# Full 128 by 128 stationary operands for four small matmul groups of a hybrid decoder layer

## The chip, the cores and the metric

The kernel runs on the eight cores of one Trainium2 chip, one sequence of the batch on each core, with nothing exchanged between them. The metric is the device time of one execution in microseconds (us), taken on the slowest core.

## What is computed

One layer of a decoder with two kinds of heads side by side. The reference, cut to what matters:

```python
def hybrid_mixer(h, ...):
    proj = h @ w_in + b_in
    q_s, k_s, v_s, q_g, k_g, v_g, r_g, g_lr = split(proj)      # g_lr: 16 columns
    o_s = sliding_window_gqa(q_s, k_s, v_s, sinks)             # 8 heads, 2 kv heads, window 128, 16 meta keys
    log_g = log_sigmoid(g_lr @ w_gate_lr2 + b_gate_lr2) / 16   # 16 -> 256
    o_g = chunked_gla(q_g, k_g, v_g, log_g)                    # 4 heads, key 64, value 128
    o_g = rms_norm(o_g) * silu(r_g)
    return concat(o_s, o_g) @ w_out

def sliding_window_gqa(...):
    s_meta = q . k_meta * scale - slope * distance             # always visible
    s_band = q . k * scale - slope * distance                  # own and previous 128 tokens
    p = softmax([s_meta, s_band, sink]); o = p[:, :-1] @ v

def chunked_gla(...):                                          # per chunk
    o = (q * exp(b)) @ S + causal(q k^T decay) @ v
    S = exp(b_last) * S + (k * exp(b_last - b))^T @ v

h = LN(x_with_meta); h = LN(alpha * h + hybrid_mixer(h)); h = LN(alpha * h + swiglu(h))
```

x has 8 sequences of 4096 tokens with 1024 channels; the feed-forward layer has 2816 channels.

## The kernel before

The 4096 tokens of a core are worked in 8 blocks of 512, each of four tiles of 128 tokens. All matrix products run in bf16 but for the gates, which are fp32. Weights are cast once to bf16 by GpSimd's DMA queue during block 0, written to memory and then streamed through five buffers `WS` by SyncE's queue.

The order of the work is a list of steps (kind, block, index), written out by functions (`first_order`, `front_steps`, `tile_steps`, `end_steps`), and every engine walks through the same list and does its part of each step. So the feed-forward matmuls of one block (`gg` and `gp`, 44 "halves" of eight matmuls, then `dn`) lie between the mixer steps of the next block. The steps that matter here:

- front of a block: `k`, `vs`, `gl` (the low-rank gate projection with `WGL`, into `GLR`), `q`, `lg` (gate logits, `GLR` times `WG2`, L595), `cu` (cumulative sums of the gates, L607), `qg`, `kg`, `vg`, `rg`.
- each of four tiles, with two head groups (`sc`, index 2j and 2j+1): `sc` forms scores of the own keys (L721), of the keys of the tile before (L723) and of the 16 meta keys (L724, `KMT`); `mk`, `pv` (L737 to L740) mask and weigh the values; `kt` transposes keys of the linear heads, which ScalarE copies to `KH`; `o` forms the output of the linear heads (L679 and L681) and then the update of their state (L688, `KH` times `VG`). From the output, ScalarE takes squares, GpSimd the root, and VectorE forms the gated output `OGB` (L1103), which frees the PSUM bank that a later `sc` takes. `ot` and `op` transpose and project the tile before; VectorE adds the residual (L1130) and takes a layer norm (L938 to L952).
- PSUM banks 0 to 3 go round in turn among the mixer steps; 4 to 7 belong to the feed-forward layer, whose VectorE parts are L1135 and L1143 (to `AT`) and whose second product is L766.

L536 is the helper that issues a group of matmuls. Every engine waits by semaphores; TensorE's wait for a bank is in `bank`. The stationary operand of a matmul is the argument `lhsT`; the profile prints its rows and columns as 128*128, or, for the four groups in question, 128*16 (L724 and the group on `WGL`), 128*64 (L688) and 32*128 (L595).

Of the kernel before, what the change touches and what calls it, by code (L numbers as in the profile page):

```python
# [19 lines left out]
TB = 512  # L20
LN8 = float(np.log(0.125))
NS = 5
NWI, NWD = 9, 11

C_TRI, C_Q, C_K, C_QG, C_KG, C_GLR, C_GN, C_SINK, C_NH, C_EPS = 0, 128, 136, 138, 140, 142, 143, 144, 152, 156
NC32 = 160
B_ID, B_CUR, B_PREV, B_ONE, B_ONEM = 0, 128, 256, 384, 448
NC16 = 512
V_GLA, V_SWA, V_R = 0, 512, 640


def host_consts():
# [7 lines left out]
    c16[:, B_PREV:B_PREV + 128] = j > i  # L40
    c16[:, B_ONE:B_ONE + 64] = 1.0
    c16[0:16, B_ONEM:B_ONEM + 64] = 1.0
    c16[32, B_ONEM:B_ONEM + 64] = 1.0
    c["c16"] = c16.astype(bf)
# [13 lines left out]
    c["kbrows"] = kb.astype(bf)  # L58
    km = np.ones((4, 2, 32, 16), np.float32)
    km[0] = (np.arange(16) - 16.0)[None, None, :]  # L60
    km[2] = (1.0 - 4.0 * (np.arange(32) // 4))[None, :, None]
    c["kmrows"] = km.astype(bf)
# [182 lines left out]
def build(nblk):  # L245
# [9 lines left out]
    btok = di("btok", [1152])  # L255
    wg2 = di("wg2", [32, 256])
    w_out = di("w_out", [2, 128, 4096])
# [4 lines left out]
    kbrows = di("kbrows", [4, 2, 640], BF16)  # L262
    kmrows = di("kmrows", [4, 2, 32, 16], BF16)
    out = nc.dram_tensor("out", [S, D], F32, kind="ExternalOutput").ap()
# [13 lines left out]
    with ExitStack() as es:  # L278
        sb = lambda n, s, d: es.enter_context(nc.sbuf_tensor(n, s, d))
        WS = [sb(f"WS{i}", [128, 2048], BF16) for i in range(NS)]  # L280
        W_OUT = sb("W_OUT", [128, 8, D], BF16)
        WGL = sb("WGL", [128, 8, 16], BF16)
        LNC = sb("LNC", [128, 6, D], F32)
        BTOK = sb("BTOK", [128, 1152], F32)
        C32 = sb("C32", [128, NC32], F32)
        C16 = sb("C16", [128, NC16], BF16)
        WG2 = sb("WG2", [32, 256], F32)
        TOK = [sb(f"TOK{i}", [128, D], F32) for i in range(12)]
# [6 lines left out]
        VS = sb("VS", [128, 5, 2, 65], BF16)  # L295
        KMT = sb("KMT", [128, 2, 32, 16], BF16)
        VM = sb("VM", [128, 2, 65], BF16)
# [4 lines left out]
        SGF = [sb(f"SGF{i}", [128, TB], F32) for i in range(2)]  # L302
        GLR = sb("GLR", [32, TB], F32)
        GLRM = sb("GLRM", [32, 16], F32)
# [5 lines left out]
        VG = sb("VG", [128, 4, TB], BF16)  # L310
        KH = sb("KH", [128, 2, 128], BF16)
        AM = sb("AM", [128, 4, 128], BF16)
# [8 lines left out]
        PB = [es.enter_context(nc.psum_tensor(f"PB{i}", [128, 512], F32)) for i in range(8)]  # L321
        PH = [p[:].bitcast(BF16) for p in PB]
        EB1 = G32[:, 0:2, :]
        EB2 = G32[:, 2:4, :]
# [49 lines left out]
        def _(sp):  # L374
# [36 lines left out]
            for step in order:  # L411
                kind, b, i = step
                if kind == "set":
# [11 lines left out]
                    sp.dma_start(out=KST[64:68, :, :], in_=kbrows).then_inc(m_aug, 16)  # L425
                    sp.dma_start(out=KMT[64:68, :, :, :], in_=kmrows).then_inc(m_aug, 16)
                elif kind == "xl":
# [24 lines left out]
        def _(pool):  # L452
# [10 lines left out]
            for step in order:  # L463
                kind, b, i = step
                T = 4 * b + i
                if kind == "set":
                    pool.memset(QST[64:128, :, :], 0.0).then_inc(g_set, 1)
                    pool.memset(KST[64:128, :, :], 0.0).then_inc(g_set, 1)
                    pool.memset(KMT[64:128, :, :, :], 0.0).then_inc(g_set, 1)
                    on.wait_ge(g_set, 3)  # L470
                    on.wait_ge(m_x[1], 16)
                    cast_in(0)
                    pool.dma_start(out=WGL[:].rearrange("p k n -> p (k n)"), in_=w_glr).then_inc(m_wgl, 16)
                elif kind == "pv" and b == 0:
# [33 lines left out]
        def _(pe):  # L508
# [3 lines left out]
            def bank(k, s, v):  # L512

                if k in freed:
                    on.wait_ge(*freed[k])
                freed[k] = (s, v)
                return PB[k]
# [15 lines left out]
            def mm_group(o, pairs):  # L533
                n = len(pairs)
                for idx, (l, r) in enumerate(pairs):
                    ins = pe.matmul(o, lhsT=l, rhs=r, start=(idx == 0), stop=(idx == n - 1))  # L536
                return ins

            for step in order:
# [42 lines left out]
                elif kind == "gl":  # L582
                    on.wait_ge(m_wgl, 16)
                    o = bank(bk[0], a_glr, b + 1)
                    mm_group(o[0:16, :], [(WGL[:, kk, :], HT0[:, kk, :]) for kk in range(8)]).then_inc(p_gl, 1)
                    if b == 0:
                        o = bank(bk[1], a_meta, 5)
                        mm_group(o[0:16, 0:16], [(WGL[:, kk, :], HMT[:, kk, :]) for kk in range(8)]).then_inc(p_meta, 1)
                elif kind == "lg":
# [8 lines left out]
                    if b == 0 and i == 1:  # L598
                        on.wait_ge(a_meta, 5)
                        o = bank(bk[1], a_meta, 6)  # L600
                        pe.matmul(o[0:16, 0:256], lhsT=GLRM[:, :], rhs=WG2[:, :], start=True, stop=True).then_inc(p_meta, 1)
                elif kind == "cu":
# [70 lines left out]
                elif kind == "o":  # L673
# [10 lines left out]
                    on.wait_ge(a_kh, T + 1)  # L684
                    o = bank(bk[1], d_u, T + 1)
                    for h in range(4):
                        p, r = h // 2, 64 * (h % 2)
                        ins = pe.matmul(o[r:r + 64, p * 128:(p + 1) * 128], lhsT=KH[:, p, r:r + 64],  # L688
                                        rhs=VG[:, i, h * 128:(h + 1) * 128], start=True, stop=True)
                    ins.then_inc(p_u, 1)  # L690
# [18 lines left out]
                elif kind == "sc":  # L709
# [12 lines left out]
                    if t > 0:  # L722
                        pe.matmul(prev[:, :], lhsT=KST[:, k, 128 * j:128 + 128 * j], rhs=qv, start=True, stop=True).then_inc(p_sc, 1)  # L723
                    pe.matmul(met[0:16, :], lhsT=KMT[:, k, t, :], rhs=qv, start=True, stop=True).then_inc(p_sc, 1)  # L724
                elif kind == "pv":
# [53 lines left out]
        def _(act):  # L779
            on = Waits(act)  # L780
            for step in order:
# [26 lines left out]
                elif kind == "k":  # L808
# [9 lines left out]
                    if b == 0:  # L818
                        on.wait_ge(p_meta, 2)
                        for k in range(2):  # L820
                            rows = slice(64 * k, 64 * k + 64)
                            act.activation(out=KMT[0:64, k, :, :], in_=PB[bk[1]][rows, 0:16].unsqueeze(1)
                                           .broadcast_to([64, 32, 16]), func=AF.Identity, bias=bias(C_K + k, rows),
                                           scale=1.0).then_inc(a_meta, 1)
# [71 lines left out]
                elif kind == "kt":  # L896
                    on.wait_ge(p_kt, T + 1)
                    act.activation(out=KH[:], in_=PH[bk[0]][:, 0:256].rearrange("p (k t) -> p k t", k=2), func=AF.Copy).then_inc(a_kh, 1)
                elif kind == "o":
# [31 lines left out]
        def _(dve):  # L931
# [23 lines left out]
            for step in order:  # L955
# [20 lines left out]
                elif kind == "gl" and b == 0:  # L976
# [3 lines left out]
                    for h in range(8):  # L980
                        k, g = h // 4, h % 4
                        ins = dve.tensor_scalar(out=PTM[32:33, k, g * 128:(g + 1) * 128].rearrange("p (a c) -> p a c", a=2), in0=C16[32:33, B_ONE:B_ONE + 64].unsqueeze(1)
                                                .broadcast_to([1, 2, 64]), scalar1=C32[32:33, C_SINK + h:C_SINK + h + 1],
                                                scalar2=None, op0=ALU.mult)
# [177 lines left out]
def lay_out(inputs, bi):  # L1162
# [25 lines left out]
    m["btok"] = c(np.concatenate([b_in[1280:1792], b_in[640:768], b_in[1792:2304]]))  # L1188
    wg2 = np.zeros((32, 256), np.float32)
    wg2[0:16] = f("w_gate_lr2")[0]  # L1190
# [16 lines left out]
```

## Time and profile before

| what | us |
|---|---|
| time, median of 3 runs | 1687.3 |
| all runs | 1687.3, 1864.2, 1686.48 |
| span of the profiled execution, slowest core | 1680.4 |
| fastest core of it | 1675.5 |
| TensorE matmul busy | 1506.5 |
| TensorE weight load busy | 780.8 |
| VectorE busy | 975.7 |
| ScalarE busy | 550.2 |
| GpSimd busy | 238.2 |

The profiled execution has no time of its own beside the span of its cores, from the first to the last instruction. The median of the timed runs stands 6.9 us above it. Busy time of matmuls overlaps: one that starts while another streams is counted once, and its end is modelled, so the start of each is the sharper number. A few matmul records are missing from the trace.

### The profile page before, as it was taken

What the parts mean: (1) busy time and instruction counts of PE and PEld (TensorE: products, weight loads), DVE (VectorE), ACT (ScalarE), POOL (GpSimd) and SP (SyncE); (2) the same over time, 40 slices, a digit from 0 to 9 for tenths busy, and PEclk for the clock granted to TensorE, in tenths of its full rate; (3) what the DMA queues carried; (4) which work ended last, traced back from release to release, by engine and by line L of the source; (5) the groups of instructions that cost most, each with busy time, mean ns of one, the idle gap of its engine ahead of it and who ended that gap; (6) DMA issues with size and microseconds to landing.
All of it is one profiled execution on the core that took longest, in us unless ns stands there. A gap on an engine that the chain in (4) does not pass through costs nothing.

```text
span 1680.4 us, 26895 instructions; the slowest of 8 cores (1675.5 to 1680.4 us)
## 1 busy us (share of the span) xinstructions
PE 1506.5 (90%) x8991; PEld 780.8 (46%) x9154; DVE 975.7 (58%) x1733; ACT 550.2 (33%) x1046; POOL 238.2 (14%) x244
## 2 busy tenths in 40 slices
PE   1873559999999999999999999999999999999996
PEld 1451235444644456444654456444654446444442
DVE  5274414656666675666666675666656675662735
ACT  2542233333333352333433342333433343331110
POOL 4021200111110120011100120011101120110101
PEclk9996779999999999999999999999999999999998
DMA  9999998323642346223643246223642245323542
GB/s 193 247 131 131 186 125 214 119 96 126 202 149 101 111 155 208 93 101 136 203 139 113 101 157 208 101 101 126 209 143 101 101 153 165 110 99 127 188 163 100
DMA packets 62349, 240.77 MB, mean 143 GB/s; under 512 B 7484, under 2 KB 7772, under 8 KB 61556
## 3 DMA queue, kind: packets, MB, share of 16 engines
q1 hardware_dynamic: 54104, 196.01, 35.1%
q0 software_dynamic: 7248, 39.88, 13.7%
q10 hardware_dynamic: 864, 3.15, 0.6%
q8 instruction: 78, 1.28, 0.3%
q14 instruction: 55, 0.45, 0.1%
HBM read 240.62 MB, written 38.80 MB: 166 GB/s over the span
## 4 chain that ended last, share of the span: by engine, by line
PE 72%; DVE 14%; issue 6%; DMA 3%; another core or an unknown queue 2%; POOL 2%; ACT 1%; DVEq 1%; ACTq 0%; SPq 0%; POOLq 0%
PE PB L536 50%; PE PB L766 14%; DMA WS<-wi_s 2%; DVE TOK L952 2%; DVE OGB L1103 2%; DVE SGF L1135 1%; DVE AT L1143 1%; DVE LNS L938 1%; DVE LNS L939 1%; POOL LNS L488 1%; PE PB L560 1%; DVE TOK L1157 1%; PE PB L724 1%; PE PB L721 1%
## 5 line engine op out<-in xcount | busy, mean ns | idle before, releaser
L536 PE MATMUL PB<-HT,WS 128*128 128x512 bf16 x3277 | 771.0, 384 | 52.2 <-DMA WS<-gu_s 27.5
L536 PEld LDWEIGHTS PB<-HT,WS 128*128 128x128 bf16 x3392 | 320.4, 99 | 420.8 <-issue 80.2
L766 PE MATMUL PB<-WS,AT 128*128 128x512 bf16 x1293 | 298.2, 379 | 10.8 <-DVE AT L1143 7.0
L488 POOL TENSOR_TENSOR LNS<-LNS,C 128x1 f32<-128x1 f32 (+1 forms) x97 | 140.9, 1452 | 921.8 <-DVE LNS L943 921.8
L928 ACT ACTIVATE SGF<-PB 128x512 f32<-128x512 f32 x176 | 104.9, 596 | 412.9 <-PE PB L536 412.6
L1135 DVE SCALAR_TENSOR_TENSOR SGF<-SGF,PB 128x512 f32<-128x512 f32 x176 | 120.7, 686 | 196.8 <-ACT SGF L928 196.5
L766 PEld LDWEIGHTS PB<-WS,AT 128*128 128x128 bf16 x1328 | 125.8, 98 | 161.1 <-issue 22.2
L1143 DVE SCALAR_TENSOR_TENSOR AT<-SGF,PB 128x512 bf16<-128x512 f32 x176 | 120.5, 684 | 60.9 <-PE PB L536 58.9
L952 DVE SCALAR_TENSOR_TENSOR TOK<-TOK,LNS,LNC 128x1024 f32<-128x1024 f32 x96 | 123.1, 1282 | 33.2 <-POOL LNS L488 33.1
L536 PE MATMUL PB<-WS,HT 128*128 128x256 bf16 (+1 forms) x1152 | 120.1, 265 | 7.4 <-DMA WS<-wi_s 7.4
L806 ACT ACTIVATE HT<-PB 128x1024 bf16<-128x1024 bf16 x64 | 64.9, 1024 | 179.8 <-PE PB L560 179.8
L536 PE MATMUL PB<-W_OUT,OT 128*128 128x512 bf16 x501 | 118.0, 387 | 5.7 <-ACT OT L910 5.0
L944 DVE SCALAR_TENSOR_TENSOR TOK<-TOK,LNS,LNC 128x1024 f32<-128x1024 f32 x96 | 122.5, 1276 | 0.0
L536 PEld LDWEIGHTS PB<-WS,HT 128*128 128x128 bf16 x1152 | 105.0, 100 | 25.0 <-issue 8.5
L1157 DVE SCALAR_TENSOR_TENSOR TOK<-TOK,PB 128x512 f32<-128x512 f32 x60 | 37.2, 683 | 114.0 <-PE PB L766 114.0
L1130 DVE SCALAR_TENSOR_TENSOR TOK<-TOK,PB 128x512 f32<-128x512 f32 x64 | 43.8, 687 | 78.5 <-PE PB L536 78.5
L801 ACT ACTIVATE HB<-TOK 128x1024 bf16<-128x1024 f32 x64 | 66.5, 1051 | 56.9 <-DVE TOK L952 56.9
L536 PEld LDWEIGHTS PB<-W_OUT,OT 128*128 128x128 bf16 x512 | 50.9, 100 | 67.4 <-issue 9.9
L917 ACT ACTIVATE PT<-PB 128x512 bf16<-128x512 f32 x64 | 38.1, 595 | 133.4 <-PE PB L721 128.0
L560 PE MATMUL PB<-C,HB 128*128 128x128 bf16 x512 | 40.0, 226 | 43.6 <-ACT HB L801 43.6
L938 DVE BATCH_NORM_STATS2 LNS<-TOK 128x6 f32<-128x512 f32 x96 | 66.3, 690 | 12.5 <-DMA TOK<-x 6.0
L939 DVE BATCH_NORM_STATS2 LNS<-TOK 128x6 f32<-128x512 f32 x96 | 64.9, 676 | 0.0
(139 smaller groups left out, 1341.4 us busy)
## 6 DMA issues: line engine op xcount, KB each, us to landing
WS<-gu_s SPq DMA_DIRECT2D x176, 512.0 KB, 3.3
WS<-wd_s SPq DMA_DIRECT2D x88, 512.0 KB, 3.2
WS<-wi_s SPq DMA_DIRECT2D x63, 512.0 KB, 4.3
TOK<-x SPq DMA_DIRECT2D x32, 512.0 KB, 9.6
out<-TOK POOLq DMA_DIRECT2D x32, 512.0 KB, 3.1
gu_s<-w_gu POOLq DMA_DIRECT2D x22, 512.0 KB, 18.1
wd_s<-w_fd POOLq DMA_DIRECT2D x11, 512.0 KB, 21.7
WS<-w_in POOLq DMA_DIRECT2D x5, 512.0 KB, 14.6
```

The costliest lines, as they stand in the source:

```text
L488: pool.tensor_tensor(out=L[:, 14:15], in0=L[:, 14:15], in1=C32[0:L.shape[0], C_NH:C_NH + 1], op=ALU.pow).then_inc(g_rs, 1)
L536: ins = pe.matmul(o, lhsT=l, rhs=r, start=(idx == 0), stop=(idx == n - 1))
L766: ins = pe.matmul(PB[own + j][:, :], lhsT=AT[:, fc, j * 128:(j + 1) * 128], rhs=W[:, w0:w0 + 512], start=(fc == 0), stop=(fc == NFC - 1))
L801: act.activation(out=HB[n % 2][:], in_=TOK[tok(b, i)][:], func=AF.Copy).then_inc(a_hb, 1)
L806: act.activation(out=dst[:, :, i * 128:(i + 1) * 128], in_=PH[bk[0]].rearrange("p (k t) -> p k t", k=8), func=AF.Copy).then_inc(a_ht, 1)
L928: act.activation(out=SGF[i % 2][:], in_=PB[4 if i % 2 == 0 else 6][:, :], func=AF.Tanh, scale=0.5).then_inc(a_sg, 1)
L938: dve.bn_stats(out=L[:, 0:6], in_=t[:, 0:512])
L939: dve.bn_stats(out=L[:, 6:12], in_=t[:, 512:1024]).then_inc(d_ls, 1)
L944: dve.scalar_tensor_tensor(out=t, in0=t, scalar=L[:, 12:13], in1=LNC[0:P, gain, :], op0=ALU.subtract, op1=ALU.mult).then_inc(d_lt, 1)
L952: dve.scalar_tensor_tensor(out=t, in0=t, scalar=L[:, 14:15], in1=LNC[0:P, gain + 1, :], op0=ALU.mult, op1=ALU.add).then_inc(d_lo, 1)
L1135: dve.scalar_tensor_tensor(out=SGF[i % 2][:], in0=SGF[i % 2][:], scalar=1.0, in1=PB[4 + 2 * (i % 2)][:, :], op0=ALU.add, op1=ALU.mult).the ...
L1143: dve.scalar_tensor_tensor(out=AT[:, i, :], in0=SGF[i % 2][:], scalar=0.5, in1=PB[5 + 2 * (i % 2)][:, :], op0=ALU.mult, op1=ALU.mult).then ...
```

## The change

All four kinds of small stationary operand become 128 by 128. The number of matmuls, their order and their moving operands stay.

- Meta keys: `KMT` is laid out by tile, then head group, then key, and has 36 tiles instead of 32; a matmul takes 128 neighbouring columns, its own 16 first, and writes 128 rows of PSUM, of which 16 are read.
- Low-rank gate weights: `WGL` gets zeros behind it, and each matmul takes 128 columns that begin with its own 16.
- State update: ScalarE writes `KH` into `KHZ`, in which each head's 64 columns stand beside 64 zeros, and the two heads of a pair are summed into the same PSUM region instead of being written to its two halves.
- Gate logits: `GLR` and `WG2` have 128 rows, the latter with zeros below row 16, instead of 32.
- GpSimd writes the zeros at the start, and TensorE waits for them (`g_set` at 5) ahead of `gl` and of the state update. Two tables of ones that nothing needs otherwise leave `c16`.

```diff
 NS = 5
+NT = 36
 NWI, NWD = 9, 11
...
 NC32 = 160
-B_ID, B_CUR, B_PREV, B_ONE, B_ONEM = 0, 128, 256, 384, 448
-NC16 = 512
+B_ID, B_CUR, B_PREV = 0, 128, 256
+NC16 = 384
 V_GLA, V_SWA, V_R = 0, 512, 640
...
     c16[:, B_PREV:B_PREV + 128] = j > i
-    c16[:, B_ONE:B_ONE + 64] = 1.0
-    c16[0:16, B_ONEM:B_ONEM + 64] = 1.0
-    c16[32, B_ONEM:B_ONEM + 64] = 1.0
     c["c16"] = c16.astype(bf)
...
     c["kbrows"] = kb.astype(bf)
-    km = np.ones((4, 2, 32, 16), np.float32)
+    km = np.ones((4, 32, 2, 16), np.float32)
     km[0] = (np.arange(16) - 16.0)[None, None, :]
-    km[2] = (1.0 - 4.0 * (np.arange(32) // 4))[None, :, None]
+    km[2] = (1.0 - 4.0 * (np.arange(32) // 4))[:, None, None]
     c["kmrows"] = km.astype(bf)
...
     btok = di("btok", [1152])
-    wg2 = di("wg2", [32, 256])
+    wg2 = di("wg2", [128, 256])
     w_out = di("w_out", [2, 128, 4096])
...
     kbrows = di("kbrows", [4, 2, 640], BF16)
-    kmrows = di("kmrows", [4, 2, 32, 16], BF16)
+    kmrows = di("kmrows", [4, 32, 2, 16], BF16)
     out = nc.dram_tensor("out", [S, D], F32, kind="ExternalOutput").ap()
...
         W_OUT = sb("W_OUT", [128, 8, D], BF16)
-        WGL = sb("WGL", [128, 8, 16], BF16)
+        WGL = sb("WGL", [128, 240], BF16)
         LNC = sb("LNC", [128, 6, D], F32)
...
         C16 = sb("C16", [128, NC16], BF16)
-        WG2 = sb("WG2", [32, 256], F32)
+        WG2 = sb("WG2", [128, 256], F32)
         TOK = [sb(f"TOK{i}", [128, D], F32) for i in range(12)]
...
         VS = sb("VS", [128, 5, 2, 65], BF16)
-        KMT = sb("KMT", [128, 2, 32, 16], BF16)
+        KMT = sb("KMT", [128, NT, 2, 16], BF16)
         VM = sb("VM", [128, 2, 65], BF16)
...
         SGF = [sb(f"SGF{i}", [128, TB], F32) for i in range(2)]
-        GLR = sb("GLR", [32, TB], F32)
+        GLR = sb("GLR", [128, TB], F32)
         GLRM = sb("GLRM", [32, 16], F32)
...
         VG = sb("VG", [128, 4, TB], BF16)
-        KH = sb("KH", [128, 2, 128], BF16)
+        KHZ = sb("KHZ", [128, 2, 256], BF16)
         AM = sb("AM", [128, 4, 128], BF16)
...
         PH = [p[:].bitcast(BF16) for p in PB]
+        KMF = KMT[:].rearrange("p t k m -> p (t k m)")
+        KH = KHZ[:].rearrange("p k (x c) -> p k x c", c=64)[:, :, 0:4:3, :]
         EB1 = G32[:, 0:2, :]
...
                     sp.dma_start(out=KST[64:68, :, :], in_=kbrows).then_inc(m_aug, 16)
-                    sp.dma_start(out=KMT[64:68, :, :, :], in_=kmrows).then_inc(m_aug, 16)
+                    sp.dma_start(out=KMT[64:68, 0:32, :, :], in_=kmrows).then_inc(m_aug, 16)
                 elif kind == "xl":
...
                     on.wait_ge(g_set, 3)
+                    pool.memset(WGL[:, 128:240], 0.0).then_inc(g_set, 1)
+                    pool.memset(KHZ[:, :, 64:192], 0.0).then_inc(g_set, 1)
                     on.wait_ge(m_x[1], 16)
                     cast_in(0)
-                    pool.dma_start(out=WGL[:].rearrange("p k n -> p (k n)"), in_=w_glr).then_inc(m_wgl, 16)
+                    pool.dma_start(out=WGL[:, 0:128], in_=w_glr).then_inc(m_wgl, 16)
                 elif kind == "pv" and b == 0:
...
                     on.wait_ge(m_wgl, 16)
+                    on.wait_ge(g_set, 5)
                     o = bank(bk[0], a_glr, b + 1)
-                    mm_group(o[0:16, :], [(WGL[:, kk, :], HT0[:, kk, :]) for kk in range(8)]).then_inc(p_gl, 1)
+                    mm_group(o[:, :], [(WGL[:, kk * 16:kk * 16 + 128], HT0[:, kk, :]) for kk in range(8)]).then_inc(p_gl, 1)
                     if b == 0:
                         o = bank(bk[1], a_meta, 5)
-                        mm_group(o[0:16, 0:16], [(WGL[:, kk, :], HMT[:, kk, :]) for kk in range(8)]).then_inc(p_meta, 1)
+                        mm_group(o[0:16, 0:16], [(WGL[:, kk * 16:kk * 16 + 16], HMT[:, kk, :]) for kk in range(8)]).then_inc(p_meta, 1)
                 elif kind == "lg":
...
                         o = bank(bk[1], a_meta, 6)
-                        pe.matmul(o[0:16, 0:256], lhsT=GLRM[:, :], rhs=WG2[:, :], start=True, stop=True).then_inc(p_meta, 1)
+                        pe.matmul(o[0:16, 0:256], lhsT=GLRM[:, :], rhs=WG2[0:32, :], start=True, stop=True).then_inc(p_meta, 1)
                 elif kind == "cu":
...
                     o = bank(bk[1], d_u, T + 1)
+                    on.wait_ge(g_set, 5)
                     for h in range(4):
-                        p, r = h // 2, 64 * (h % 2)
-                        ins = pe.matmul(o[r:r + 64, p * 128:(p + 1) * 128], lhsT=KH[:, p, r:r + 64],
-                                        rhs=VG[:, i, h * 128:(h + 1) * 128], start=True, stop=True)
+                        p, r = h // 2, h % 2
+                        ins = pe.matmul(o[:, p * 128:(p + 1) * 128], lhsT=KHZ[:, p, r * 128:(r + 1) * 128],
+                                        rhs=VG[:, i, h * 128:(h + 1) * 128], start=(r == 0), stop=(r == 1))
                     ins.then_inc(p_u, 1)
...
                         pe.matmul(prev[:, :], lhsT=KST[:, k, 128 * j:128 + 128 * j], rhs=qv, start=True, stop=True).then_inc(p_sc, 1)
-                    pe.matmul(met[0:16, :], lhsT=KMT[:, k, t, :], rhs=qv, start=True, stop=True).then_inc(p_sc, 1)
+                    pe.matmul(met[:, :], lhsT=KMF[:, 32 * t + 16 * k:32 * t + 16 * k + 128], rhs=qv, start=True, stop=True).then_inc(p_sc, 1)
                 elif kind == "pv":
...
                             rows = slice(64 * k, 64 * k + 64)
-                            act.activation(out=KMT[0:64, k, :, :], in_=PB[bk[1]][rows, 0:16].unsqueeze(1)
-                                           .broadcast_to([64, 32, 16]), func=AF.Identity, bias=bias(C_K + k, rows),
+                            act.activation(out=KMT[0:64, :, k, :], in_=PB[bk[1]][rows, 0:16].unsqueeze(1)
+                                           .broadcast_to([64, NT, 16]), func=AF.Identity, bias=bias(C_K + k, rows),
                                            scale=1.0).then_inc(a_meta, 1)
...
                     on.wait_ge(p_kt, T + 1)
-                    act.activation(out=KH[:], in_=PH[bk[0]][:, 0:256].rearrange("p (k t) -> p k t", k=2), func=AF.Copy).then_inc(a_kh, 1)
+                    act.activation(out=KH, in_=PH[bk[0]][:, 0:256].rearrange("p (k x c) -> p k x c", k=2, x=2), func=AF.Copy).then_inc(a_kh, 1)
                 elif kind == "o":
...
                         k, g = h // 4, h % 4
-                        ins = dve.tensor_scalar(out=PTM[32:33, k, g * 128:(g + 1) * 128].rearrange("p (a c) -> p a c", a=2), in0=C16[32:33, B_ONE:B_ONE + 64].unsqueeze(1)
+                        ins = dve.tensor_scalar(out=PTM[32:33, k, g * 128:(g + 1) * 128].rearrange("p (a c) -> p a c", a=2), in0=C16[32:33, B_CUR + 64:B_CUR + 128].unsqueeze(1)
                                                 .broadcast_to([1, 2, 64]), scalar1=C32[32:33, C_SINK + h:C_SINK + h + 1],
...
     m["btok"] = c(np.concatenate([b_in[1280:1792], b_in[640:768], b_in[1792:2304]]))
-    wg2 = np.zeros((32, 256), np.float32)
+    wg2 = np.zeros((128, 256), np.float32)
     wg2[0:16] = f("w_gate_lr2")[0]
...
```

## Rows read from the trace of the kernel before

**Rows 1.** The page: span, and busy us (share) of each engine.

```profile
span 1680.4 us, 26895 instructions; the slowest of 8 cores (1675.5 to 1680.4 us)
...
PE 1506.5 (90%) x8991; PEld 780.8 (46%) x9154; DVE 975.7 (58%) x1733; ACT 550.2 (33%) x1046; POOL 238.2 (14%) x244
```

**Rows 2.** Stretches: us, busy us (count) by engine, clock, DMA share, GB/s.

```profile
215.00:300.00 85.00, 66.57 (x399) 37.97 (x405) 28.11 (x51) 26.65 (x51) 3.66 (x7) 0.88 0.91 179
...
610.70:801.00 190.30, 184.45 (x1118) 96.07 (x1138) 120.66 (x214) 67.80 (x129) 26.15 (x24) 1.00 0.40 139
```

**Rows 3.** Waits of TensorE, 0 to 252 us: total, times, longest.

```profile
PE PB L536 <- DMA WS<-gu_s: 27.5, 1, 27.5
```

**Rows 4.** Waits of TensorE in one steady block (610.7 to 800.9 us).

```profile
PE PB L721 <- DVE OGB L1103: 2.3, 2, 1.2
PE PB L766 <- DVE AT L1143: 1.0, 1, 1.0
```

**Rows 5.** By form, weight loads: count, busy us, mean ns, idle before.

```profile
L721 PEld LDWEIGHTS PB<-QST,KST 128*128 128x128 bf16 x64 | 6.3, 98 | 32.6 <-issue 29.2
...
L724 PEld LDWEIGHTS PB<-QST,KMT 128*16 128x16 bf16 x64 | 5.5, 85 | 27.5 <-issue 27.5
```

**Rows 6.** Groups of instructions by form, a half-width TensorE matmul.

```profile
L688 PE MATMUL PB<-VG,KH 128*64 128x128 bf16 x128 | 9.8, 234 | 0.0
```

**Rows 7.** Timeline around a meta-key matmul (L724): start us, us, engine, line, op, shapes.

```profile
710.50 0.38 PE L721 MATMUL PB<-QST,KST 128*128 128x512 bf16 x1
710.72 0.38 PE L723 MATMUL PB<-QST,KST 128*128 128x512 bf16 x1
711.03 0.38 PE L724 MATMUL PB<-QST,KMT 128*16 128x512 bf16 x1
711.34 0.82 PE L536 MATMUL PB<-HT,WS 128*128 128x512 bf16 x3
```

**Rows 8.** Timeline of TensorE around a state update (L688).

```profile
713.47 0.22 PE L681 MATMUL PB<-SBF,QTZ 128*128 128x128 bf16 x1
713.62 0.30 PE L688 MATMUL PB<-VG,KH 128*64 128x128 bf16 x4
713.85 0.82 PE L536 MATMUL PB<-HT,WS 128*128 128x512 bf16 x3
```

**Rows 9.** Timeline of TensorE at the low-rank gate weights (WGL).

```profile
610.30 0.50 PE L536 MATMUL PB<-WS,HT 128*128 128x128 bf16 x6
610.73 1.89 PE L536 MATMUL PB<-HT,WGL 128*16 128x512 bf16 x8
612.78 0.38 PE L536 MATMUL PB<-HT,WS 128*128 128x512 bf16 x1 [0.16 <-issue]
```

**Rows 10.** Timeline of TensorE around the gate logits (L595).

```profile
617.31 0.59 PE L536 MATMUL PB<-HT,WS 128*128 128x512 bf16 x2
617.84 1.99 PE L595 MATMUL PB<-WG,GLR 32*128 32x256 f32 x8
619.76 0.61 PE L536 MATMUL PB<-HT,WS 128*128 128x512 bf16 x2
```

**Rows 11.** Timeline of TensorE at the cumulative sums (L607), fp32.

```profile
624.95 1.95 PE L607 MATMUL PB<-C,GE 128*128 128x128 f32 x16
626.74 0.38 PE L536 MATMUL PB<-HT,WS 128*128 128x512 bf16 x1
```

**Rows 12.** Chain of waits in tile 1: start us, us, what.

```profile
686.45 0.70 DVE TOK L1130
...
695.13 1.05 DVE OGB L1103 x4
...
696.43 0.38 PE PB L721
```

**Rows 13.** Timeline of TensorE at its longest steady wait.

```profile
338.40 0.38 PE L721 MATMUL PB<-QST,KST 128*128 128x512 bf16 x1 [2.04 <-DVE OGB L1103]
```

**Rows 14.** Busy time by stretch, right behind that wait.

```profile
338.80:342.40 3.60, 3.60 (x10) 1.15 (x10) 0.56 (x1) 1.54 (x3) 0.00 (x0) 0.53 0.00 0
```

## The prediction

> **What bounds the kernel now.** I read the page first: TensorE is busy for 90% of a span of 1680.4 us [rows 1]. Then the busy time by stretch: from 420 us on, five stretches of 190.2 us repeat, one for each block of 512 tokens, with TensorE busy 184.45 us of each at full clock, and the DMA engines at 0.40 [rows 2]. The earlier stretch 215 to 300 us is another regime: TensorE works 66.57 of 85 us at a mean clock of 0.88, the DMA engines are 0.91 busy [rows 2], and one wait for a weight chunk lasted 27.5 us [rows 3]. Third, the waits of TensorE inside one steady block: two of 1.2 us ahead of L721, for VectorE's gated output, and one of 1.0 us ahead of L766, for VectorE's activation product [rows 4]. So a steady block is TensorE's own time, except on three stretches where VectorE comes last. This decides what a saved TensorE nanosecond is worth.
>
> The durations do not show what the change touches: a load of 16 columns takes 85 ns and one of 128 takes 98 [rows 5], a half-width matmul 234 ns [rows 6]. It is the distance from start to start that shows it, so I read the timeline around each form. Two distances are the measure: eight matmuls of 512 columns last 1.89 us, the last one 0.38, so they start 0.216 apart; six of 128 columns last 0.50, the last one 0.22, so 0.056 apart [rows 9].
>
> **The change, part by part.** The matmuls stay as many, with the same moving columns; what goes is the change of array shape around them.
>
> Meta keys (L724). Two full matmuls of 512 columns start 0.22 us apart (710.50, 710.72). Then the one with 16 stationary columns starts 0.31 later, the next full one again 0.31 later, and three of those last 0.82 where 2 x 0.216 + 0.38 gives 0.81 [rows 7]. That is 0.09 + 0.09 + 0.01, with rounding 0.20 us a step, 64 steps [rows 5]: 12.8 us. Those hundredths of rounding are why I carry 0.20 rather than 0.19.
>
> State update (L688). Full matmuls of 128 columns are 0.056 apart; from the last L681 at 713.47 to the next stage at 713.85 pass 0.38 us, and that stage is 0.01 late too [rows 8]. In full shape this is five distances of 0.056, or 0.28. Saved: 0.11 us, 32 times, 3.5 us. Here something is also given up. The four half-width matmuls together show 0.30 us, where one alone shows 0.234 [rows 6, 8], so they run side by side in pairs; in full shape they follow one another. But entering and leaving the shape costs more than that, since 0.38 is over 0.28.
>
> Beside it: the Trainium skill, "TensorEngine Tiling (Array Packing)", Overview and Key Properties, speaks against this part, as it offers up to a twofold gain for 64 stationary columns, with tiles that work independently; the same list says that a change of the tiling mode drains the engine. By the first statement alone the change would lose on L688, by the row it gains 3.5 us in the sum.
>
> Low-rank gate weights. Nine distances (one record between the groups is missing, hence the wait of 0.16 put down to issue) take 612.78 - 610.73 = 2.05 us against 9 x 0.216 = 1.94 [rows 9]; and the group starts at 610.73 where the matmul before it started at 610.30 + 5 x 0.056 = 610.58, 0.15 for a distance of 0.056. Together 0.11 + 0.09 = 0.20 us a block, 1.6 us.
>
> Gate logits (L595). The last full matmul ahead starts at 617.31 + 0.22 = 617.53, the next stage at 619.76, 2.23 us for nine distances of 0.216, and 0.01 to 0.02 is late behind [rows 10]. Saved 0.30 us a block, 2.4 us. That fp32 operands are not the reason is shown by L607: sixteen fp32 matmuls in full shape take 626.74 - 624.95 = 1.79, sixteen times 0.112, with nothing lost at their end [rows 11].
>
> Sum on TensorE's own queue: 12.8 + 3.5 + 1.6 + 2.4 = 20.3 us, 2.54 a block.
>
> The new loads of 128 columns: a load shows 85 ns for 16 columns and 98 for 128 [rows 5], beneath a matmul distance of 216, so nothing; if a load were not covered at all, the difference of the rows is 13 ns on 64 + 64 loads, 1.7 us. For L688 the spacing is 56 ns; L679 and L681, full and 128 columns wide, keep it [rows 8].
>
> Elsewhere: the wider copies of the meta keys on ScalarE (once), two more memsets on GpSimd ahead of its wait for x, the strided target of the KH copy (32 times, off the path, needed some stages later), and the wait for these memsets on TensorE, met long before: nothing. If that cover were gone, all is once and under 1 us. The gate table is 96 KB larger and c16 32 KB smaller, 64 KB more on DMA engines that are the limit at the start; at the 179 GB/s of the stretch 215 to 300 [rows 2] this is 0.36 us. Bounds 0 and 0.4; I take 0.3 lost.
>
> **What of the 20.3 us reaches the end.** A saving counts only where TensorE comes last.
> - In tile 1 of a block VectorE starts at 686.45 with the residual of the tile before and works without a break to the gated output, which ends at 696.18; L721 starts at 696.43 [rows 12]. Between those ends lie the L724 step of the tile's second head pair and its L688 step. TensorE doing them faster only waits longer for the same VectorE chain: 0.31 us lost. Tile 2 has the same wait, tile 3 the wait at L766 [rows 4]. So 3 x 0.31 = 0.93 us of each block are swallowed.
> - Tile 0, the first L724 step of tiles 1 to 3, the gate weights and the logits lie where TensorE waits for nobody: 5 x 0.20 + 0.11 + 0.20 + 0.30 = 1.61 us kept. Blocks 2 to 7: 6 x 1.61 = 9.7 us.
> - Block 1: its front is behind weight DMAs, and its first tile already waits for the gated output. Kept: one L724 step of tile 0 and the first of the other three tiles, 0.8 us.
> - Block 0: TensorE waits 27.5 us for a weight chunk behind it [rows 3]; kept 0, at the most 2.5.
>
> Sum: 9.7 + 0.8 + 0 - 0.3 = 10.2 us. The profiled span is 1680.4; the median of the runs is 1687.3, 6.9 more, for what lies around the span, and I leave that as it is: span 1670.2, time 1677.1. What is late next: the two waits at L721 grow from 1.2 to about 1.5 us, the one at L766 from 1.0 to 1.3.
>
> **Rivals.**
> 1. Nothing is swallowed: VectorE's three chains begin earlier because its inputs come earlier. For it: each chain starts on a TensorE result. Against: the two steps lie behind that start. It gives 1687.3 - 20.3 = 1667.0.
> 2. The shape costs nothing by itself; the 0.09 us come from something else that stays, as the start of a new PSUM bank or of a new operand. For it: each sits between two groups. Against: the group behind L607 is a new one too, with new operands and a new bank, and has no such gap [rows 11]. It gives 1687; where half of the steps keep their gap, 1682.
> 3. Side by side was worth more than the gaps around it. The four half-width matmuls take two distances of 0.056 and the full ones four, so the state update costs 0.11 instead of giving 0.11. Against: the whole step takes 0.38 now and five full distances are 0.28 [rows 8]. It is kept once a block, 7 x 0.22 = 1.5 us: 1678.6. (This is the outcome by the page on tiling named above.)
> 4. Slower: TensorE's clock. The granted clock fell to half for 3.4 us after the wait of 2.04 us at L721 (0.53 over 338.8 to 342.4) [rows 13, 14], and not after those of 1.2 us, since the steady block shows 1.00 [rows 2, 4]. The change makes longer waits, 1.5 us. If each of the 18 such waits in blocks 2 to 7 were followed by the same, each would cost half of 3.4, 1.7 us: +30.6 - 10.2 = +20.4, 1707.7. The mechanism is slower than before from the seventh such fall on. Against it: 1.5 lies nearer to 1.2 than to 2.04.
>
> **How the numbers follow.** Forecast 0.62; its own range 1673 to 1681, from block 0 giving 2.5 and from start-up noise (the cores' spans lie 5 us apart [rows 1]). Rival 1: 0.08. Rival 2 in full or half: 0.16. Rival 3: 0.04. Rival 4, mostly only a few falls: 0.06. Rest 0.04. Leaving out 2 in 10 gives 1667 to 1685; rival 1 at 1667.0 is just inside and half of rival 2 too. A measurement of this kernel tells about 2%, 34 us, from no change; no case but a fully developed rival 4 with slower start-up comes near this, so within 2% has 0.95, faster by more 0.02, slower by more 0.03.
>
> **What would show it.** In the new profile: L724 0.22 us behind L723 and 0.22 ahead of the next; L688 at distances of 0.056; the groups of gate weights and logits 0.22 from their neighbours; steady blocks 188.6 us apart instead of 190.2; the two waits at L721 near 1.5 and that at L766 near 1.3; busy time of TensorE hardly lower, although the span is. I am wrong if the gaps stay (rival 2), if the waits do not grow while blocks shorten by 2.5 (rival 1), or if the granted clock shows new stretches at 1.2 GHz in the steady part (rival 4).

## The result, and the profile after

The changed kernel takes 1673.6 us (median of 4 runs; 1673.12 the fastest). Its ratio to the kernel before is 0.9928, with a 95% interval of 0.9908 to 0.9947: 0.7% faster, some 12 us (9 to 15.5 by the interval). In a larger set of runs (e1 below) the ratio is 0.9930, 0.9905 to 0.9955. In some executions of either kernel one die runs at a lower granted clock and the time is 1710 us or more, and the ratios leave these out.

The page of the profiled execution:

```profile
span 1671.6 us, 27061 instructions; the slowest of 8 cores (1665.2 to 1671.6 us)
...
PE 1496.7 (90%) x9154; PEld 791.5 (47%) x9154; DVE 974.9 (58%) x1733; ACT 549.8 (33%) x1046; POOL 235.3 (14%) x246
```

TensorE's busy time fell by 10 us on these two pages and its share stayed at 90% [rows 1]. The true fall is larger, since the trace before lacks 163 of the 9154 matmuls: cores with all 9154 records have 1512 to 1520 us before (cores 1 to 3) and 1497 to 1502 after (cores 0, 1 and 3). By stretch:

```profile
215.00:300.00 85.00, 64.65 (x404) 37.43 (x402) 27.70 (x50) 26.43 (x51) 3.76 (x8) 0.88 0.94 186
...
610.00:798.60 188.60, 183.42 (x1141) 97.50 (x1139) 120.55 (x214) 67.75 (x129) 25.85 (x24) 1.00 0.42 140
```

A steady block is now 188.6 us long, with TensorE busy for 183.4; before it was 190.2 with 184.45 [rows 2], which is too low for the same missing records. On core 1 before, where none is missing, TensorE is busy for 185.93 of the 190.20 us from 608.90 to 799.10, and on core 0 after for 183.39 of the 188.60 from 606.80 to 795.40: 2.54 us less. The stretch from 215 to 300 us looks as before.

Around the meta keys (now L728), the state update (L692), the gate weights and the gate logits (L598), the timeline of TensorE on the profiled core reads (start us, us, engine, line, operation, shapes). First the meta keys:

```profile
708.49 0.38 PE L725 MATMUL PB<-QST,KST 128*128 128x512 bf16 x1
708.71 0.38 PE L727 MATMUL PB<-QST,KST 128*128 128x512 bf16 x1
708.92 0.38 PE L728 MATMUL PB<-QST,KMT 128*128 128x512 bf16 x1
709.14 0.81 PE L538 MATMUL PB<-HT,WS 128*128 128x512 bf16 x3
```

The state update:

```profile
711.26 0.22 PE L684 MATMUL PB<-SBF,QTZ 128*128 128x128 bf16 x1
711.32 0.39 PE L692 MATMUL PB<-VG,KHZ 128*128 128x128 bf16 x4
711.54 0.38 PE L538 MATMUL PB<-HT,WS 128*128 128x512 bf16 x1
```

The gate weights:

```profile
609.79 0.44 PE L538 MATMUL PB<-WS,HT 128*128 128x128 bf16 x5
610.07 1.89 PE L538 MATMUL PB<-HT,WGL 128*128 128x512 bf16 x8
611.80 1.46 PE L538 MATMUL PB<-HT,WS 128*128 128x512 bf16 x6
```

The gate logits:

```profile
616.76 0.38 PE L538 MATMUL PB<-HT,WS 128*128 128x512 bf16 x1
616.98 1.89 PE L598 MATMUL PB<-WG,GLR 128*128 128x256 f32 x8
618.70 0.81 PE L538 MATMUL PB<-HT,WS 128*128 128x512 bf16 x3
```

Every distance is that of the plain stream: 0.22 between L727, L728 and the next stage, where it was 0.31 [rows 7]; from the last L684 at 711.26 to the next stage at 711.54 0.28, where it was 0.38 [rows 8]. From the start of the gate weights to the next stage pass 611.80 - 610.07 = 1.73 us, eight distances of 0.216 [rows 9], and from the start of the gate logits to the next stage 618.70 - 616.98 = 1.72 [rows 10]. All read 128*128.

The waits of TensorE in one steady block:

```profile
PE PB L725 <- DVE OGB L1107: 2.9, 2, 1.5
PE PB L770 <- DVE AT L1147: 1.3, 1, 1.3
```

Those ahead of the own-key scores (L725) grew from 1.2 to 1.5 us each and the one ahead of L770 from 1.0 to 1.3 [rows 4]. The part of the saving that lies there was handed over to the wait.

### The profile page after: what moved, and what is told of

The parts are those of the page before. It is cut to its first block, busy times and chain, and to the rows that moved or that the text cites. A ratio compares the mean times of both kernels' runs of the same rounds, so it can differ in the third digit from the quotient of the medians.

```text
span 1671.6 us, 27061 instructions; the slowest of 8 cores (1665.2 to 1671.6 us)
## 1 busy us (share of the span) xinstructions
PE 1496.7 (90%) x9154; PEld 791.5 (47%) x9154; DVE 974.9 (58%) x1733; ACT 549.8 (33%) x1046; POOL 235.3 (14%) x246
## 4 chain that ended last, share of the span: by engine, by line
PE 72%; DVE 13%; issue 6%; DMA 3%; another core or an unknown queue 2%; POOL 2%; ACT 1%; DVEq 1%; ACTq 0%; SPq 0%; POOLq 0%
PE PB L538 50%; PE PB L770 14%; DMA WS<-wi_s 2%; DVE TOK L956 2%; DVE OGB L1107 2%; DVE AT L1147 1%; DVE LNS L942 1%; DVE SGF L1139 1%; DVE LNS L943 1%; POOL LNS L490 1%; PE PB L562 1%; DVE TOK L1161 1%; PE PB L725 1%; DVE PT L1116 1%
## 5 line engine op out<-in xcount | busy, mean ns | idle before, releaser
L538 PE MATMUL PB<-HT,WS 128*128 128x512 bf16 x3392 | 782.0, 383 | 55.3 <-DMA WS<-gu_s 30.2
L538 PEld LDWEIGHTS PB<-HT,WS 128*128 128x128 bf16 x3392 | 327.1, 98 | 427.3 <-issue 72.1
L770 PE MATMUL PB<-WS,AT 128*128 128x512 bf16 x1328 | 301.2, 379 | 10.1 <-DVE AT L1147 9.2
L770 PEld LDWEIGHTS PB<-WS,AT 128*128 128x128 bf16 x1328 | 126.0, 98 | 163.0 <-issue 24.3
```

Of the source, the lines that this page charges most:

```text
L770: ins = pe.matmul(PB[own + j][:, :], lhsT=AT[:, fc, j * 128:(j + 1) * 128], rhs=W[:, w0:w0 + 512], start=(fc == 0), stop=(fc == NFC - 1))
```

## The experiments

The steady blocks are so regular that one profile sizes an edit to some hundredths of a microsecond. The measure is the first and last start of the weight loads on `WGL` from block 2 to block 7 (six groups of eight loads, five block lengths and, at the end, 1.3 us within the last group). Kernel before, then changed kernel, core 0 of each:

```profile
L536 PEld LDWEIGHTS PB<-HT,WGL x48: 85/90/90, 420.5 to 1373.0; 128*16 128x16 bf16 x48
```

```profile
L538 PEld LDWEIGHTS PB<-HT,WGL x48: 97/98/98, 418.3 to 1362.6; 128*128 128x128 bf16 x48
```

1373.0 - 420.5 - 1.3 = 951.2, or 190.24 a block; 1362.6 - 418.3 - 1.3 = 943.0, or 188.60. On one core the blocks repeat to 0.02 us; between the cores of a profile their length differs by up to 0.04, so a last digit of one or two hundredths says nothing. From the start of the last of these groups to the end of the span pass 307.4 us in the median of the cores, 309.0 before: block 7 gains the same.

**e1, the changed kernel again.** No edit, five rounds.

> The changed kernel again, for the size of the gain in whole times and for where in the execution it lies. Theory (the gain is the steady blocks' 1.64 us each, seven of them counting, start-up adds noise only): steady blocks 188.6 us apart on every core, against 190.2 before; whole time 10 to 12 us under the kernel before, ratio 0.993 to 0.994. Rival (the start-up stage gained too, so that the fixed 6.9 us between span and median hid part of the gain): ratio 0.992 or below, and block 2 beginning earlier than before's 415 to 420 us on most cores.

Ratio 0.9930 (0.9905 to 0.9955); blocks 188.57 to 188.61 us apart on the eight cores. Block 2 began at 416.6 us in the median of the cores, at 419.6 in the first profile of the same kernel and at 418.7 in that of the kernel before, so a gain or loss in the start-up of 2 us cannot be seen in single profiles. Every run carries its cores' spans, and the whole time is 1.5 us over the largest one in both kernels: 1673.12 and 1671.6, 1669.98 and 1668.4, and for the kernel before 1682.37 and 1680.8. The rival is not shown: the ratio is not at 0.992 or below, and block 2 began earlier than before in this profile and later in the first one. Blocks 1 to 7 hold 11.5 us (block 1 below), which is all that the ratios show.

**e2, the small gate table.**

```diff
-    wg2 = di("wg2", [128, 256])
+    wg2 = di("wg2", [32, 256])
...
+                    for r in (1, 2, 3):
+                        on.wait_ge(g_set, 4 + r)
+                        pool.memset(WG2[32 * r:32 * r + 32, :], 0.0).then_inc(g_set, 1)
```

> The changed kernel with the gate table loaded as 32 rows again (32 KB) and its 96 rows of zeros written by GpSimd. Theory (64 KB more on busy DMA engines cost about 0.3 us): 0 to 0.5 us under the changed kernel, not to be told apart. Rival (the larger table delays x and the first layer norm by more): first transposes of TensorE over 1 us earlier than in the changed kernel and the time 1 to 3 us lower.

Ratio 0.9921 (0.9889 to 0.9952), the first transposes at 22.2 us against 22.3, both medians of the cores. TensorE does not start over 1 us earlier, as the rival would have it, and the larger table costs nothing that these runs can tell. The edit also puts three memsets and their waits ahead of GpSimd's first cast, which could hide a small gain; the 0.3 us of the prediction are neither shown nor excluded.

**e3 and e4, the covered and the uncovered steps apart.** e3 keeps the small shapes but for the steps that lie beneath the VectorE chains (meta keys of the second head group and state update, tiles 1 to 3); e4 is the reverse. The test in the code, for the meta keys and for the state update:

```diff
+                    j_, wide = i // 2, i % 2 == 1 and i // 2 > 0          # e3; e4: not (...)
+                        if i > 0:                                         # e3; e4: i == 0
```

> Only the steps that lie under a VectorE chain have the full shape: in tiles 1 to 3 the meta keys of the second head group and the state update; everything else has the small shape as before. Theory (they are swallowed): steady blocks stay 190.2 us apart; the two waits at the own-key scores grow from 1.2 to 1.5 us and the one at the second feed-forward product from 1.0 to 1.3. Rival (a saving counts wherever it lies, the block gains 1.64 of 2.54 us in equal shares): 0.60 us less, 189.6 apart, waits near 1.2.

> The opposite: full shape everywhere but in those steps. Theory: steady blocks 188.6 us apart like the changed kernel's, with the three waits at 1.2, 1.2 and 1.0 us. Rival of equal shares: 189.2 apart.

Loads on `WGL` and waits of a steady block, core 0, e3:

```profile
L538 PEld LDWEIGHTS PB<-HT,WGL x48: 85/90/90, 420.1 to 1372.6; 128*16 128x16 bf16 x48
```

```profile
PE PB L729 <- DVE OGB L1115: 3.0, 2, 1.5
PE PB L778 <- DVE AT L1155: 1.3, 1, 1.3
```

and e4:

```profile
L538 PEld LDWEIGHTS PB<-HT,WGL x48: 98/98/98, 415.0 to 1359.4; 128*128 128x128 bf16 x48
```

```profile
PE PB L729 <- DVE OGB L1115: 2.3, 2, 1.2
PE PB L778 <- DVE AT L1155: 1.0, 1, 1.0
```

e3 has the block length of the kernel before, 190.23 us, and the longer waits, 1.5 and 1.3; e4 has that of the changed kernel, 188.60, and the short ones, 1.2 and 1.0. Equal shares would have given 189.6 and 189.2. On the eight cores e3's blocks are 190.21 to 190.24 us apart, against 190.24 before: of the 0.95 us a block that TensorE saves in the covered steps, at most 0.03 comes through. Each of the two was timed once (1693.4 and 1672.6 us), too little to compare whole times.

**e5 to e8, one group at a time,** on the kernel before; each edit is that part of the diff.

> The kernel before with the full shape for the meta keys alone. Theory (five of eight steps in a block are not covered, 0.20 us each): steady blocks 190.24 - 1.02 = 189.22 us apart. Rival of equal shares (0.65 of 8 x 0.20): 189.2 as well, so this run sizes the step and does not tell the two apart.

> The kernel before with the full shape for the state update alone. Theory: one of four steps counts, 0.11 to 0.12 us: blocks 190.12 us apart. Rival 3 of the prediction (two half-width matmuls side by side were worth more): 190.35, slower than before. Equal shares: 189.95.

> The kernel before with 128 stationary columns for the low-rank gate weights alone. Theory: 0.20 us a block, all of it kept: 190.04 apart. Where the group has no such cost: 190.24.

> The kernel before with 128 rows for the gate logits alone (fp32). Theory: 0.30 us a block, all kept: 189.94 apart, of which 0.10 is an fp32 weight load that the change of shape leaves uncovered. If only the two changes of shape count: 190.04.

Loads on `WGL` in e5, core 4:

```profile
L538 PEld LDWEIGHTS PB<-HT,WGL x48: 85/90/90, 413.9 to 1361.3; 128*16 128x16 bf16 x48
```

In e6, core 0:

```profile
L538 PEld LDWEIGHTS PB<-HT,WGL x48: 85/90/90, 413.9 to 1365.8; 128*16 128x16 bf16 x48
```

In e7:

```profile
L537 PEld LDWEIGHTS PB<-HT,WGL x48: 97/98/98, 416.8 to 1368.3; 128*128 128x128 bf16 x48
```

In e8:

```profile
L536 PEld LDWEIGHTS PB<-HT,WGL x48: 85/90/90, 416.1 to 1367.2; 128*16 128x16 bf16 x48
```

| only | block, us | saved | of the theory |
|---|---|---|---|
| meta keys | 189.22 | 1.02 | 1.02 |
| state update | 190.12 | 0.12 | 0.11 to 0.12 |
| gate weights | 190.04 | 0.20 | 0.20 |
| gate logits | 189.94 | 0.30 | 0.30 |

They add to 1.64, the whole; each is good to the 0.01 or 0.02 between cores. The theory had been sized from the traces of before and after, so this tests that each saving belongs to its own edit and that they add. The whole times, 1682 to 1684 us for the fastest run of e6, e7 and e8, cannot show such sizes. Rival 3 is out: the state update gains although its four matmuls no longer run side by side. The Trainium skill, "TensorEngine Tiling (Array Packing)", Key Properties, says both that tiles run in parallel and that a change of the tiling mode drains the engine. Here the second outweighs the first, with 0.38 us before [rows 8] against 0.28.

**e9 and e12, other widths.** The changed kernel with 96, then 64, stationary columns for the meta keys:

```diff
-  pe.matmul(met[:, :], lhsT=KMF[:, 32 * t + 16 * k:32 * t + 16 * k + 128], ...)
+  pe.matmul(met[0:96, :], lhsT=KMF[:, 32 * t + 16 * k:32 * t + 16 * k + 96], ...)     # e12: 64
```

> The changed kernel with 96 instead of 128 stationary columns for the meta keys. Theory (any shape other than the full one costs the change of shape, whatever its width): gaps ahead of and behind each meta-key matmul back at 0.31 us, steady blocks 188.6 + 1.0 = 189.6 us apart. Rival (the cost grows with the columns left out, 32 instead of 112): gaps near 0.24 us, blocks 188.9 apart.

> The changed kernel with 64 stationary columns for the meta keys, where 96 showed no gap. Theory as amended by e9 (a width over 64 counts as the full shape, 64 and below as another one, as the state update's 64 did): distances of 0.31 us ahead of and behind each meta-key matmul, steady blocks 188.60 + 1.0 = 189.6 apart. Rival (only widths far below, such as 16, cost anything when the matmul is a single one): 0.22 us distances and 188.60.

e9: the form of the weight load, the timeline at a meta-key matmul, and the loads on `WGL`:

```profile
L728 PEld LDWEIGHTS PB<-QST,KMT 128*96 128x96 bf16 x64 | 7.9, 123 | 7.5
```

```profile
709.00 0.38 PE L728 MATMUL PB<-QST,KMT 128*96 128x512 bf16 x1
709.22 0.59 PE L538 MATMUL PB<-HT,WS 128*128 128x512 bf16 x2
```

```profile
L538 PEld LDWEIGHTS PB<-HT,WGL x48: 97/98/98, 421.5 to 1365.9; 128*128 128x128 bf16 x48
```

e12: the timeline at a meta-key matmul, and the loads on `WGL`:

```profile
709.26 0.40 PE L728 MATMUL PB<-QST,KMT 128*64 128x512 bf16 x1
709.60 0.60 PE L538 MATMUL PB<-HT,WS 128*128 128x512 bf16 x2
```

```profile
L538 PEld LDWEIGHTS PB<-HT,WGL x48: 97/98/98, 419.6 to 1369.6; 128*128 128x128 bf16 x48
```

With 96 columns the next stage starts 0.22 us behind the meta keys and the block stays 188.60: my expectation of gaps, and the theory that any shape but the full one costs, fell. With 64 the next stage starts 0.34 behind, and the block is 189.72, 1.12 us longer over five uncovered steps, 0.22 each, 0.02 more than 16 columns cost. So in these four widths it is not the columns left out that cost but the kind of shape, and 96 is of one kind with 128. The Trainium skill, "TensorEngine Tiling (Array Packing)", Available Configurations, lists column tiles of 128, 64 and 32. The two runs agree with a width being taken up to the next of these. The 96 columns do load slower, 123 ns against 98 for 128 [rows 5], beneath a distance of 216. The Trainium skill, "TensorE: Matmul & The Clock Gate", Weight-path perf modes, ties the fast weight load to full 128 columns. The two durations agree with that.

**e10, a half of the feed-forward ahead of the scores,** on the changed kernel, since the covered savings wait to be used:

```diff
-    s = [("sc", b, 2 * j), half, half, ("mk", b, 2 * j), ("kt", b, j), ("am", b, j), half]
+    s = [half, ("sc", b, 2 * j), half, ("mk", b, 2 * j), ("kt", b, j), ("am", b, j), half] if j > 0 else \
+        [("sc", b, 2 * j), half, half, ("mk", b, 2 * j), ("kt", b, j), ("am", b, j), half]
```

> The changed kernel with one half of the feed-forward (eight matmuls, 1.73 us) moved ahead of the first scores of tiles 1 to 3. Theory (TensorE waits there only for the VectorE chain behind it, 1.5 us twice a block, and has other work): both waits at the own-key scores go, the swallowed savings come back; steady blocks 185.7 to 186.5 us apart, time 1.0 to 1.2% under the changed kernel's. Rival (VectorE is the bound of the tiles, so the wait comes back elsewhere, at the masked weights or at the gated output's transpose): blocks at 188 or above.

```profile
L539 PEld LDWEIGHTS PB<-HT,WGL x48: 97/98/98, 409.5 to 1336.4; 128*128 128x128 bf16 x48
```

```profile
PE PB L771 <- DVE AT L1148: 1.3, 1, 1.3
PE PB L539 <- DVE TOK L1162: 0.5, 1, 0.5
PE PB L563 <- ACT HB L806: 0.3, 1, 0.3
```

Blocks are 185.10 us apart, 3.5 less, and so below the 185.7 to 186.5 that I expected; the waits at the own-key scores are gone and the one at the second product stays. The ratio to the kernel before is 0.9780 (0.9767 to 0.9792), with 1644.4 us in the median of the runs that it uses, 1.5% under the changed kernel by the two ratios (0.9780 and 0.9930) where I had 1.0 to 1.2: this version beats both. It gives a little more than the 2.9 us of waits in the profile, since a wait counts from the modelled end of the matmul before, 0.38 us after its start, while the next could start after 0.216: 0.16 more at each of the two. The last 0.2 to 0.3 I have not traced.

**e11, the same order with the small shapes of before.**

> The small shapes of the kernel before in the order of e10 (one half of the feed-forward ahead of the first scores of tiles 1 to 3). Theory (what was swallowed was swallowed by the VectorE chain alone; with it covered, only the steps under the chain that ends at L766 in tile 3 are lost): the shapes are worth 2.59 - 0.32 = 2.27 us a block here, so steady blocks 185.10 + 2.27 = 187.37 us apart. Rival (the shapes are worth the same 1.64 in any order): 186.74.

```profile
L537 PEld LDWEIGHTS PB<-HT,WGL x48: 85/90/90, 414.2 to 1352.3; 128*16 128x16 bf16 x48
```

187.37 us a block, ratio 0.9866 (0.9846 to 0.9885). With the two tiles covered, the shapes are worth 2.27 us a block instead of 1.64, as the cover theory says to a hundredth; the rival's 186.74 is out. Order and shapes together give more than the sum of each alone, 5.14 against 2.87 + 1.64.

## Why the prediction was right or wrong

**Right, shown.** The size of each step, read from the distance of starts: 0.20, 0.11, 0.20, 0.30 us (e5 to e8). That three VectorE chains in each steady block swallow their share, and which steps those are (e3, e4, and e11 from the other side). The steady block of 188.6, the waits of 1.5, 1.5 and 1.3 us. Rival 1 (nothing swallowed) and rival 2 (the shape costs nothing) are out; rival 3 as well.

One sign missed beside them. TensorE's busy time was to be "hardly lower", and it fell by the whole 2.54 us a block, as the result section shows on cores without missing records. A matmul of 512 columns is drawn 0.38 us long, longer than the 0.31 between the starts around a meta-key matmul, so the lost time stood in the profile as busy time and not as a gap.

**Rival 4** did not come: the steady blocks show a granted clock of 1.00, with waits of 1.5 us in each. Its price was real, however. In block 1 the wait of 2.0 us is still there and is still followed by 3.4 us at half clock, on six of eight cores in the profiles before and after and on three in that of e1. From the first score of block 1 to block 2 (weight load to weight load) those cores take 150.45 us and the others 148.78 in the changed kernel, 152.08 and 150.42 before: 1.67 us, where I had 1.7. In the profiles of e10 and e11 no core shows this stretch.

**Wrong, and the step that failed.** Three steps failed. The call that no change could be told hangs on the second; the first and the third moved the number.

First the anchor. I put the time at the median of the runs shown and took the 6.9 us between it and the profiled span as what lies around a span. The runs of e1 show 1.5 us there, in both kernels, so that the profiled execution of before would have been timed at 1681.9 and the timed ones had longer spans. It was the spread between executions: the kernel before reached from 1679 to 1687 us in all the runs that the ratios use but one (1698.5). From the profiled execution the same sum ends at 1680.4 + 1.5 - 10.2 = 1671.7, and the runs of the changed kernel lie at 1669.9 to 1674.4. The 1677.1 was too high by some 3.5 us. The anchor accounts for 5.4 of error in that direction and the sum for another 1.3 (third, below), which together overshoot to 1670.4, still within those runs; what is left is the spread of the start-up. That the measured time lies inside the range of 1673 to 1681, at its low end, is partly luck: the range was drawn for block 0 and start-up noise and not for these two errors.

Second, the bound. I wrote that a measurement tells about 2% from no change and gave "within 2%" 0.95, which says that no change can be told. Several rounds told 0.7% with an interval of 0.2% to either side, and it excludes 1. My own sum of 10 us, more than the 5 us between the cores and out of blocks that repeat to 0.02 us, was a forecast of a gain and should have been stated as one.

Third, a term of the sum. I counted 0.8 us kept in block 1; its tiles kept 1.5. TensorE's waits there, on core 0 before:

```profile
288.90 0.38 PE L721 MATMUL PB<-QST,KST 128*128 128x512 bf16 x1 [1.12 <-DVE OGB L1103]
...
313.21 0.38 PE L721 MATMUL PB<-QST,KST 128*128 128x512 bf16 x1 [1.16 <-DVE OGB L1103]
...
365.69 0.59 PE L766 MATMUL PB<-WS,AT 128*128 128x512 bf16 x2 [1.19 <-DVE AT L1143]
```

and on the profiled core after:

```profile
290.95 0.38 PE L725 MATMUL PB<-QST,KST 128*128 128x512 bf16 x1 [1.12 <-DVE OGB L1107]
...
315.05 0.38 PE L725 MATMUL PB<-QST,KST 128*128 128x512 bf16 x1 [1.47 <-DVE OGB L1107]
...
339.69 0.52 PE L725 MATMUL PB<-QST,KST 128*128 128x512 bf16 x1 [2.01 <-DVE OGB L1107]
...
366.78 0.59 PE L770 MATMUL PB<-WS,AT 128*128 128x512 bf16 x2 [1.49 <-DVE AT L1147]
```

The waits in tile 1 and at the second product grew by 0.31 and 0.30, as in the steady blocks, but the one at the end of tile 0 (1.12) and the one at the end of tile 2 (2.04 before [rows 13], 2.01 after) did not. The tiles of a block save 8 x 0.203 + 4 x 0.116 = 2.09 us, and 2.09 - 0.31 - 0.30 + 0.03 = 1.51 are kept. From the first score of block 1 to block 2 the gain is 150.42 - 148.78 = 1.64; some 0.1 of the rest is the change of shape ahead of block 2's gate weights, which lies within this stretch too. e3, where only the covered steps have the full shape, tests it: its cores 5 and 7, which show no lower clock here, take 150.10 and 150.08 us, 0.3 less than the 150.42 of before, so one of the three covered savings comes through in block 1 and none in a steady block. The chain of waits of the kernel before (core 0; start us, us, what) shows why tile 2 is another case here:

```profile
330.42 0.06 PE PB L681
330.47 0.23 PE PB L688 x4
330.70 0.76 PE PB L536 x3
...
331.51 2.77 PE PB L536 x12
...
334.47 1.23 POOL SS L501
...
335.84 1.03 POOL SS L504
...
337.29 0.87 DVE OGB L1103 x3
...
338.40 0.38 PE PB L721
```

It runs over TensorE's own work up to 334.28, the state update and the feed-forward matmuls behind it, then over GpSimd's sum and root, and not over a VectorE queue that had started earlier. The kernel makes GpSimd wait like this only here: while the feed-forward of block 0 runs between the mixer steps of block 1, GpSimd waits for its matmuls (`elif kind == "gp" and b == 0: on.wait_ge(p_gu, 2 * i + 2)`). What TensorE does faster ahead of it moves the whole chain. The chain of tile 0 runs the same way (core 1: sixteen of these matmuls up to 285.56, GpSimd's sum from 285.76). I had read a VectorE chain from the word "gated output" in the wait and not followed it in this block.

With this the sum is 6 x 1.64 + 1.64 = 11.5 us from the first score of block 1 to the end, against 10.2 forecast and some 12 measured. Block 0, behind the weight transfers, was taken at 0; the spread of the start-up, 2 us and more, leaves that untested, as it does the 0.3 us for the larger table.

## What to carry to other kernels

Read the distance between starts on TensorE on both sides of each matmul whose shape differs from the stream's: durations hide the change of shape, and busy time counts it as work. Widening such a matmul past 64 columns, with neighbours or zeros, cost nothing here, with its load beneath another matmul, and it was worth its distance only where TensorE came last. Elsewhere, first move independent matmuls ahead of the wait, which here gave more than the shapes did (2.87 us a block against 1.64) and made them worth more. Follow the chain behind a wait in each kind of block that the sum counts. Check that a core's trace has all its records before you read a small wait or a busy time from it. And anchor a forecast to the execution whose rows it uses.

## What the hardware showed that I had not expected

96 stationary columns cost no change of shape, 64 cost 0.22 us around one matmul, 16 cost 0.20. The second fp32 weight load behind the change of shape at the gate logits stands 0.10 us uncovered: in the kernel before, on core 1, the first two matmuls of L595 start 0.32 us apart (616.08 and 616.40) where the others are 0.216 apart, and the load of 184 ns between them starts only at 616.19. This is a third of the gate logits' cost: e8 gave 0.30 us where two changes of shape alone would have given 0.20. And a block of 189 us of mixed work on five engines repeats to 0.02 us on each of the eight cores, while the start-up of the same kernel moves by several.

A trace can lack single matmul records, and the hole looks like a wait. On core 0 before, TensorE seems to wait 0.16 us at 269.60 in block 1, with 15 matmuls behind it; on core 1, with all 9154 records, the same place has 16 matmuls and no wait, and on both cores 3.77 or 3.78 us pass from L724 to the next stage.
